# Attention round reordered: value products ahead of the second head's dense scores

### Which function is being tuned?

```python
def _dense_attention(q, k, v, scale, sink):
    ...
    def one(q_i):
        s = jnp.einsum('bqkgd,btkd->bkgqt', q_i, k).astype(jnp.float32) * scale
        p = _softmax_with_sink(s, sink).astype(v.dtype)
        return jnp.einsum('bkgqt,btkv->bqkgv', p, v)
...
def _window_attention(q, k, v, k_ctx, v_ctx, sink, scale):
    ...
    def one(args):
        q_i, k_i, v_i, m_i = args
        s_loc = jnp.einsum('bqkgd,btkd->bkgqt', q_i, k_i).astype(jnp.float32) * scale
        s_loc = jnp.where(m_i, s_loc, -jnp.inf)
        s_ctx = jnp.einsum('bqkgd,btkd->bkgqt', q_i, k_ctx).astype(jnp.float32) * scale
        p = _softmax_with_sink(jnp.concatenate([s_loc, s_ctx], axis=-1), sink).astype(v.dtype)
        return (jnp.einsum('bkgqt,btkv->bqkgv', p[..., :3 * BLOCK], v_i)
                + jnp.einsum('bkgqt,btkv->bqkgv', p[..., 3 * BLOCK:], v_ctx))
```

### What does the change do?

On TensorE, the second head's dense scores move from ahead of the value products of the round before to behind them. VectorE and ScalarE take the same order: the second head's dense maximum and exponential come behind both heads' banded ones, and on VectorE behind the mix of the round before. No instruction is added or taken away.

```diff
@@ ScalarE @@
                         if r < PAIRS:
                             weights_b(2 * r)
+                            weights_b(2 * r + 1)
                             weights_a(2 * r + 1)
-                            weights_b(2 * r + 1)
@@ VectorE @@
                         if r < PAIRS:
                             max_b(2 * r)
-                            max_a(2 * r + 1)
                             max_b(2 * r + 1)
                         if r:
                             mixed(r - 1)
+                        if r < PAIRS:
+                            max_a(2 * r + 1)
@@ TensorE @@
                         if r < PAIRS:
                             scores_b(r)
-                            scores_a(2 * r + 1)
                         if r:
                             values_a(r - 1)
                             values_b(r - 1)
+                        if r < PAIRS:
+                            scores_a(2 * r + 1)
                         if r < PAIRS:
                             turn_a(2 * r)
                             turn_b(2 * r)
```

### What did one profiled run look like?

The page is one execution under the profiler, slowest core; times in us unless marked ns, Lnnn a source line. Parts: engine busy times, 40 slices in busy tenths (PEclk is TensorE's granted clock), DMA queues, the critical chain, the costliest instruction groups (busy, mean ns, idle before and its releaser), DMA issues. The chain is left out here.

```text
span 2063.1 us, 32862 instructions
## 1 busy us (share of the span) xinstructions
PE 1954.9 (95%) x14279; PEld 1833.3 (89%) x14279; DVE 973.7 (47%) x1422; ACT 663.7 (32%) x1009; POOL 446.2 (22%) x326
## 2 busy tenths in 40 slices
PE   5999989897999999999999999989989999999996
PEld 3999966787999999999999998668879999999996
DVE  3445755677642323232555467457765332323223
ACT  2444246312322231312335432661122413122221
POOL 4000010342332030312430000013323403121144
PEclk9999999999999999999999999999999999999998
DMA  8444120101142222212254432010022122122111
GB/s 339 146 162 156 62 68 1 37 1 57 62 163 103 85 82 80 82 63 81 82 196 164 149 111 76 14 37 1 1 77 82 62 82 82 62 82 82 62 62 51
DMA packets 45630, 177.85 MB, mean 86 GB/s; under 512 B 21072, under 2 KB 22864, under 8 KB 26032
## 3 DMA queue, kind: packets, MB, share of 16 engines
q1 hardware_dynamic: 43952, 174.29, 23.9%
q10 hardware_dynamic: 1536, 1.48, 0.2%
HBM read 166.98 MB, written 8.68 MB: 85 GB/s over the span
## 5 line engine op out<-in xcount | busy, mean ns | idle before, releaser
L1409 PE MATMUL PS<-HH,HI 128*128 128x322 f32 (+1 forms) x1792 | 421.6, 317 | 5.2 <-DVE HL L934 5.2
L1409 PE MATMUL PS<-HL,HI 128*128 128x322 f32 (+1 forms) x1792 | 416.3, 314 | 0.0
L1409 PE MATMUL PS<-HH,LO 128*128 128x322 f32 (+1 forms) x1792 | 415.4, 313 | 0.0
L602 ACT CAST HI<-RAW 128x2048 fp32r<-128x2048 f32 x96 | 182.8, 1905 | 532.2 <-PE PS L1409 495.8
L1409 PEld LDWEIGHTS PS<-HH,HI 128*128 128x128 f32 x1792 | 304.5, 192 | 9.5 <-issue 9.4
L1409 PEld LDWEIGHTS PS<-HH,LO 128*128 128x128 f32 x1792 | 307.3, 192 | 0.0
L1409 PEld LDWEIGHTS PS<-HL,HI 128*128 128x128 f32 x1792 | 306.4, 192 | 0.0
L1409 PE MATMUL PS<-FH,HI 128*128 128x320 f32 x1280 | 292.9, 310 | 0.0
L1409 PE MATMUL PS<-FH,LO 128*128 128x320 f32 x1280 | 291.8, 309 | 0.0
L927 DVE TENSOR_TENSOR LO<-RAW,HI 128x2048 fp32r<-128x2048 f32 x96 | 231.7, 2414 | 105.6 <-ACT HI L602 105.6
L1409 PE MATMUL PS<-FL,HI 128*128 128x320 f32 x1152 | 263.2, 310 | 0.0
(11 more groups left out here) (270 smaller groups left out, 2458.5 us busy)
## 6 DMA issues: line engine op xcount, KB each, us to landing
RAW<-ws SPq DMA_DIRECT2D x96, 1024.0 KB, 4.8
ADA<-ada SPq DMA_DIRECT2D x48, 1024.0 KB, 5.0
X<-xT SPq DMA_DIRECT2D x1, 2560.0 KB, 16.5
X<-xT SPq DMA_DIRECT2D x2, 1280.0 KB, 5.7
xs<-X SPq DMA_DIRECT2D x1, 2560.0 KB, 8.4
X<-xs SPq DMA_DIRECT2D x2, 1280.0 KB, 5.9
yT<-YB SPq DMA_DIRECT2D x8, 320.0 KB, 2.2
ROT<-rot SPq DMA_DIRECT2D x2, 1024.0 KB, 4.8
```

Source lines behind the costliest of these rows:

```text
L602: nc.scalar.copy(HI[g % 2][:, :], RAW[g % 2][:, :]).then_inc(hi_ready, 1)
L1409: last = pe.matmul(bank(2 * u + a)[:, 0:e], w[:, cols], m[:, a, 0:e], start=(k == 0 and f), stop=(k == KT - 1 and e_))
```

### How fast was the old version?

| | |
|---|---|
| time, median of 3 runs | 2066.24 us (2066.21 to 2070.67) |
| the profiled execution's own time | 2064.92 us |
| its span | 2063.1 us |
| TensorE matmul busy | 1954.9 us (95%) |
| VectorE busy | 973.7 us (47%) |
| ScalarE busy | 663.7 us (32%) |
| GpSimd busy | 446.2 us (22%) |
| mean granted clock of TensorE | 0.979 |

### What did the forecast say?

TensorE was taken to set the pace. Seven steady rounds (6.0 us), the first round (1.2) and context rounds (0.8) make 8 us a layer, 16 for two; 2066.2 + 15.8 = 2082 us, range 2074 to 2089 us.

### Did it help?

Change in run time: +0.89%.

| | before | after |
|---|---|---|
| median | 2068.45 us (4 runs beside those of after, 2066.21 to 2072.74) | 2084.72 us (4 runs, 2083.28 to 2087.56) |
| ratio to before | | 1.0089, 95% interval 1.0065 to 1.0113 |
| span of the profiled execution | 2063.1 us | 2083.7 us |
| TensorE matmul busy | 1954.9 us | 1957.6 us |
| mean granted clock of TensorE | 0.979 | 0.969 |

The kernel is 0.9% slower, by 16.3 us. The engines do the same work (TensorE 2.7 us more busy of 20.6 us more span), so the time is in waits.

The account below looks back on a forecast made before the run.

Parts of the forecast that it names:

- TensorE sets the pace: In full attention rounds TensorE is busy 18.62 of 20 us, against VectorE's 10.10 and ScalarE's 12.59 us.
- the moved value products do not delay it: ScalarE copies their turned weights during the banded scores, so TensorE reaches the transposes L1635 at the same moment as before.
- The next dense scores start about 0.85 us later: At L1607, the second head's maximum, exponential and hand-overs need 1.9 us, with only 1.05 us of transposes standing between.
- The 0.30 us wait ahead of the broadcast of the shares stays: At L1679, TensorE's only visible wait in a full round was to remain at 0.30 us.
- the prediction's strongest way to a faster kernel: Earlier second banded exponential and mix close the 0.30 us wait in some 16 rounds: 2061 us; faster had 0.06.
- A steady round therefore grows by 0.85 us: Each steady full attention round lengthens by the 0.85 us later start of the next dense scores (L1607).
- Seven steady rounds make 6.0 us a layer: In each layer's attention, seven steady rounds at 0.85 us each add 6.0 us.
- The first round costs 1.2 us more: A layer's first attention round, which has no value products, was estimated to add 1.2 us.
- The short context rounds cost 0.8 us together: The short context rounds of a layer were to add 0.8 us together.
- Nothing later gives the time back: After L1607 the 0.85 us delay is not recovered, as every further step of the round hangs on those dense scores.

Follow-up runs that it names:

- each half of this change alone: Against the kernel before: only TensorE's order changed, 2095.16 us, ratio 1.0146; only the orders of VectorE and ScalarE changed, 2092.43 us, ratio 1.0129.

### Why was the prediction right?

The prediction was 2082 us, in a range of 2074 to 2089 us, with slower at 0.86; measured were 2084.72 us, 16.3 us more than before, against 15.8 us forecast (its terms add up to 16.0 us). The direction and the mechanism were right; several terms of the sum were not.

The main cause, shown: attention is worked in rounds of two heads and one block of 128 queries. With the value products moved up, the second head's dense scores end just ahead of the two transposes, and their maximum and exponential (0.82 us, and 0.88 us with the accumulator read) take longer than these transposes (1.05 us). The next round's dense scores go into the same pair of banks and wait for that exponential: 15.1 us in 19 places after the change, 1.0 us in 2 places before. When the changed kernel's maximum and exponential of the second head were cut to 128 of 640 columns, with every order left as changed, the wait vanished from the full rounds, a steady round (one from the middle of a layer, taken from one reciprocal of the shares to the next) fell from 10.01 to 9.05 us (9.04 before the change), and the kernel took 2072.75 us; the same cut in the kernel before gave 2063.86 us against 2065.25 us, which is no gain beyond the spread. So the cut took away 12.0 of the 19.5 us by which the changed kernel lies above these 2065.25 us.

Point by point:

- TensorE sets the pace, and the moved value products do not delay it. Right: from the start of the banded scores to the transposes of the dense weights it took 4.38 us after the change (336.82 to 341.20) and 4.47 us before (325.16 to 329.63).
- The next dense scores start about 0.85 us later, by 1.9 us of maximum, exponential and hand-overs against 1.05 us of transposes. Right: counted from the banded scores they start at 6.37 us instead of 5.52 us, 0.85 us later, and the wait there is 0.85 us.
- The 0.30 us wait ahead of the broadcast of the shares stays. Missed: it is 0.56 us, so it did not close either, as the prediction's strongest way to a faster kernel had it. The growth is not what lengthens the round: in the two kernels with the shortened chain that wait is 0.56 us (every order changed) and 0.53 us (every order as before), and a steady round takes 9.05 and 9.04 us.
- A steady round therefore grows by 0.85 us. Undersized: it grew by 0.97 us. Against the changed kernel with the shortened chain, whose orders are the same, the dense scores start 0.95 us later (6.37 against 5.42 us behind the banded ones), which is nearly all of it. From the start of the transposes to these scores the chain took 1.99 us and not 1.9 us, as the gaps between its links add up to 0.29 us and not to 0.2 us.
- Seven steady rounds make 6.0 us a layer. Undersized: the first layer's seven full rounds behind the first one grew by 7.0 us together (0.95 to 1.10 us each), those of the second layer by 8.7 us, one of them at a lower granted clock.
- The first round costs 1.2 us more. This step failed: from its first maximum to its reciprocal it took 8.25 us before and 8.26 us after in the first layer, 8.66 and 9.08 us in the second. Without value products the second head's scores stand ahead of the transposes in both kernels, and the next dense scores waited for the exponential in that round already before the change: in the first layer it was done at 304.07 us and they started at 304.13 us.
- The short context rounds cost 0.8 us together. Undersized: in the profiled execution the two took 2.7 us more in the first layer (8.07 and 4.19 us instead of 5.85 and 3.71 us, 9.56 us together) and 2.5 us more in the second. With the shortened chain, which changes nothing in these rounds, the granted clock stayed at 1.00 there and the two took 11.09 and 10.83 us, 1.5 and 1.3 us more than before; the other 1.2 us in each layer go with a lower clock (0.79 on the mean in the first of the two rounds).
- Nothing later gives the time back. Right: the rest of the kernel took 1.2 us less in the profiled execution, where the two attention stages took 21.8 us more. Of these 21.8 us some 3.9 us lie in three rounds with a lower clock (11.56 us where others took 10.01, and 8.07 and 8.12 us where 6.92 was taken elsewhere). These are terms of one profiled execution, whose own time is 20.5 us above that of before; the medians differ by 16.3 us.

That the total came so close is in part luck. The first round was put too high, the steady and the context rounds too low. And the 16.3 us are taken against four runs of the kernel before with a median of 2068.45 us; 19 later runs of that kernel had 2065.25 us (2061.06 to 2071.77), and against these the change costs 19.5 us.

The page "Perfetto Trace Analysis" of the Trainium skill says under "Matmuls" that independent matmul groups should rotate through different PSUM banks, so that the reading out of one overlaps the matmuls of the next. The trace agrees as far as it goes: dense scores that share one pair of banks waited 15.1 us for its release in the changed kernel. Before the change the value products between them hid that release, so that the sharing cost 1.0 us, in the two first rounds, which have no value products; a kernel with banks of their own was not run.

### What carries over to other kernels?

In a kernel whose engines each work a list in order, an operation that writes a shared buffer needs, between it and the next writer, enough work of its own engine to cover the readers' chain: here 1.99 us of maximum, exponential and gaps against 1.05 us of transposes, where the value products had covered it before. Before moving an operation, follow its result to the release of its buffer and see which work is left to hide that. An order changed on several engines is to be judged together: each half of this change alone was slower (2095.16 and 2092.43 us) than the whole (2084.72 us).

### What did the runs show of the hardware that was not expected?

The granted clock of TensorE fell inside the attention rounds of the changed kernel, which the kernel before showed only around its first rounds (0.90 from 300 to 320 us, 0.83 from 1300 to 1320 us). The stretches of 5 us around one such fall (length, busy us of TensorE's matmuls, of its weight loads, of VectorE, ScalarE and GpSimd; granted clock, share and GB/s of the DMAs):

```profile
365.00:370.00 5.00, 4.63 (x59) 3.76 (x60) 2.62 (x9) 2.92 (x8) 0.00 (x0) 1.00 0.02 5
370.00:375.00 5.00, 3.47 (x27) 2.50 (x26) 1.48 (x4) 3.61 (x10) 0.00 (x0) 0.96 0.00 0
375.00:380.00 5.00, 4.94 (x45) 3.90 (x43) 1.68 (x8) 1.87 (x6) 0.00 (x0) 0.70 0.00 0
380.00:385.00 5.00, 3.53 (x28) 2.21 (x28) 2.24 (x11) 2.93 (x13) 0.00 (x0) 1.00 0.01 3
```

TensorE was busy for 3.47 us of the 5 us ahead of the stretch in which the mean clock was 0.70, that is partly at 1.2 GHz and partly at 2.4 GHz. But the kernel with only VectorE's and ScalarE's orders changed has similar pauses and kept its clock in these stretches:

```profile
365.00:370.00 5.00, 3.08 (x23) 1.95 (x22) 1.68 (x4) 2.86 (x7) 0.00 (x0) 1.00 0.00 0
370.00:375.00 5.00, 5.00 (x58) 3.94 (x56) 2.62 (x8) 2.60 (x7) 0.00 (x0) 1.00 0.02 5
```

So the pauses alone do not tell when the clock falls; what else decides stays open. It is not the main cause: steady rounds at a clock of 1.00 are 0.97 us longer all the same.
